# The product with w_out as four Strassen pairs in place of sixteen direct products, with the residual partly added by DMA

## The diff under test

The 16 direct products become four more pairs (OUT to OUT+3, the last one FINAL) of 7 products of 12 matmuls: each pair takes two blocks of 128 tokens and both halves of the channels. The stationary operands are now quarters of `m` and four sums of them for each pair, which pass through the ring (one ScalarE copy and one VectorE subtraction each); the moving operands are seven sums of w_out, loaded (1 MB each) into the low halves of the slots of the down projection as the last pair there frees them, summed there (four sums), and split there in high and low parts. The first two pairs run interleaved, operand by operand: (pair, product) = (OUT, 0), (OUT+1, 0), (OUT, 1), (OUT+1, 1), then products 5, 3, 2, 4, 6 of both. The residual of the first three pairs is added by a DMA of GpSimd with `accum_op=add` into the quarter in SBUF; that of FINAL is loaded and added on VectorE. Rows are scaled in place.

Order, and SyncE's loads:

```diff
+OUT_BLOCKS = ((4, 5), (6, 7), (0, 1), (2, 3))
+OUT_SLOT = {0: 0, 1: 1, 5: 2, 3: 3, 2: 4, 4: 5, 6: 6}
 ORDER += [(p, i) for p in range(2, N_PAIRS) for i in range(PRODUCTS)]
+ORDER += [(p, i) for i in (0, 1, 5, 3, 2, 4, 6) for p in LATE]
+ORDER += [(OUT + 2, i) for i in range(PRODUCTS)]
+ORDER += [(FINAL, i) for i in (0, 1, 2, 3, 5, 4, 6)]
...
+            def load_slot(slot):
+                h, n = ((0, 0), (1, 0), (1, 1), (0, 0), (1, 1), (1, 1), (1, 0))[slot]
+                sp.wait_ge(S["mm_done"], POS[LAST, slot] + 1)
+                out_operand(r_lo_f[slot][:, :, :], h, n).then_inc(out_loaded[slot], 16)
```

GpSimd:

```diff
-            def residual(v):
-                n, t = v // CHUNKS, T_ORDER[v % CHUNKS]
-                after(pool, S["z_done"], v - 1)
-                pool.dma_start(xr[:, v % 2, :], tokens[t * P:(t + 1) * P, n * HALF:(n + 1) * HALF]) \
-                    .then_inc(xr_loaded[v % 2], 16)
+            def residual(p, n, t):
+                x, rows = QUARTERS.index((n, t)), out_block(p, n)
+                if x < 3:
+                    pool.wait_ge(S["added"], ADDED[p, (11, 22, 12)[x]])
+                else:
+                    pool.wait_ge(S["c21_done"], p + 1)
+                pool.dma_start(z[p, n, t][:, :], tokens[rows * P:(rows + 1) * P, t * HALF:(t + 1) * HALF],
+                               accum_op=ALU.add).then_inc(res_added[x][p % 2], 16)
```

ScalarE (`high` fills `w_hi` of one product, `copy_*` take a finished PSUM bank, `row_left` scales and stores):

```diff
+            def out_operand_high(slot):
+                if slot < 3:
+                    act.wait_ge(out_loaded[slot], 16)
+                else:
+                    act.wait_ge(S["out_sum_made"], (1, 2, 4, 3)[slot - 3])
+                act.activation(r_hi[slot][:, :, :], r_lo_f[slot][:, :, :], ACT.Copy).then_inc(S["r_hi"], 1)
...
             during(LAST, 6)
-            m_high(6, 1)
             last_quarter(LAST)
-            for k in range(8):
-                m_high(k, 0)
...
+            p, q = LATE
+            high(POS[q, 1])
+            copy_first(p)
+            high(POS[p, 5])
+            high(POS[q, 5])
+            copy_first(q)
+            high(POS[p, 3])
+            high(POS[q, 3])
+            copy_late_fifth(p)
+            out_operand_high(3)
...
```

TensorE:

```diff
-            for v in range(2 * CHUNKS):
-                n, t = v // CHUNKS, T_ORDER[v % CHUNKS]
...
-                for k in (0, 1, 2, 3, 4, 5, 7, 6):
...
-                    ins = three(out_bank(v)[:, :], (m_hi[k][:, s], m_lo[k][:, s]),
-                                (wo_hi[n][:, k, :], wo_lo[n][:, k, :]), k == 0, k == 6)
-                ins.then_inc(S["out_mm"], 1)
+            for p, i in ORDER[N_PAIRS * PRODUCTS:]:
+                product(p, i)
```

VectorE (`low` fills `w_lo` of one product, `token_sum` makes a sum of quarters of `m`, `add_*` a quarter of the result; `use(LAST, x)` makes the last quarters of `m`):

```diff
+            def out_operand_low(slot):
+                dve.wait_ge(S["r_hi"], 14 + slot + 1)
+                dve.tensor_tensor(r_lo[slot][:, :, :], r_lo_f[slot][:, :, :], r_hi[slot][:, :, :].bitcast(F32), ALU.subtract) \
+                    .then_inc(S["r_lo"], 1)
+            def out_sum(slot):
+                dve.wait_ge(out_loaded[slot], 16)
+                v = r_lo_f[slot][:, :, :]
+                if slot in (3, 5):
+                    dve.wait_ge(S["out_b12_loaded"], 16)
+                    ins = dve.tensor_tensor(v, v, b12_out[:, :, :], ALU.subtract)
+                else:
+                    dve.wait_ge(S["out_sum_made"], 1 if slot == 4 else 2)
+                    ins = dve.scalar_tensor_tensor(v, r_lo_f[3 if slot == 4 else 4][:, :, :], -1.0, v, ALU.mult, ALU.subtract)
+                ins.then_inc(S["out_sum_made"], 1)
...
+            use(LAST, 0)
+            out_operand_low(0)
+            during(LAST, 4)
+            token_sum(OUT, S3)
+            during(LAST, 5)
+            use(LAST, 1)
+            out_operand_low(1)
+            add_12(LAST)
+            use(LAST, 2)
+            low(POS[OUT, 1])
+            token_sum(OUT, S1)
+            use(LAST, 3)
+            low(POS[OUT + 1, 1])
+            token_sum(OUT, S2)
+            token_sum(OUT, S4)
+            low(POS[OUT, 5])
+            for s in (S3, S1, S2, S4):
+                token_sum(OUT + 1, s)
+            out_operand_low(2)
+            low(POS[OUT + 1, 5])
+            add_11(OUT)
+            out_sum(3)
+            low(POS[OUT, 3])
+            out_sum(4)
+            low(POS[OUT + 1, 3])
+            out_operand_low(3)
+            add_11(OUT + 1)
+            low(POS[OUT, 2])
+            low(POS[OUT + 1, 2])
+            out_sum(6)
+            late_fifth(OUT)
+            out_operand_low(4)
+            low(POS[OUT, 4])
+            late_fifth(OUT + 1)
+            out_sum(5)
+            low(POS[OUT + 1, 4])
+            add_12(OUT)
+            out_operand_low(5)
+            low(POS[OUT, 6])
+            add_12(OUT + 1)
+            low(POS[OUT + 1, 6])
+            add_22(OUT)
+            out_operand_low(6)
+            low(POS[OUT + 2, 0])
+            add_22(OUT + 1)
...
+            add_12(FINAL)
+            add_residual(0, 1)
+            weigh_left(6)
+            scale_from_root(6)
+            write_right(6)
+            add_22(FINAL)
+            add_residual(1, 1)
+            final_quarter()
+            scale_from_root(7)
+            weigh_left(7)
+            write_right(7)
```

More of the change, by code:

```diff
@@ L85 @@
 ADD_ORDER += [(p, c) for p in range(2, N_PAIRS) for c in (11, 22, 12)]
+ADD_ORDER += [(p, c) for c in (11, 12, 22) for p in LATE]
+ADD_ORDER += [(OUT + 2, 11), (OUT + 2, 22), (OUT + 2, 12), (FINAL, 11), (FINAL, 12), (FINAL, 22)]
 ADDED = {key: n + 1 for n, key in enumerate(ADD_ORDER)}
@@ L88 @@
 COPY_ORDER += [(p, c) for p in range(2, N_PAIRS) for c in (1, 2, 5)]
+COPY_ORDER += [(p, c) for c in (1, 5, 2) for p in LATE]
+COPY_ORDER += [(p, c) for p in (OUT + 2, FINAL) for c in (1, 2, 5)]
 COPIED = {key: n + 1 for n, key in enumerate(COPY_ORDER)}
@@ L314, in hybrid_block @@
[L314 to L321, removed]
+        mm = at("mm", [P, NK, SEQ], F32, work)
@@ new lines, in hybrid_block, with behind @@
+        m = [mm[:, n, :] for n in range(NK)]
+        b12_out = at("b12_out", [P, KH, HALF], F32, side)
+        out_sums = [at(f"out_sum{n}", [P, HALF], F32, ring_at + RING * 4096 + 2048 * n) for n in range(4)]
+        out_second = at("out_second", [P, HALF], F32, ring_at + RING * 4096 + 8192)
+        out_fifth = at("out_fifth", [P, HALF], F32, ring_at + RING * 4096 + 10240)
+        fnw = at("fnw", [P, D], F32, side)
+        zsq = at("zsq", [P, HALF], F32, side + 4096)
+        def behind(n):
+            return work + (32768 + 2048 * n if n < 4 else 49152 + 2048 * (n - 4))
@@ new lines, in right_of @@
+        def right_of(k):
+            return work + 4096 * k + 2048
+        z_at = {(OUT, 0, 0): behind(0), (OUT, 0, 1): behind(1), (OUT, 1, 0): behind(2), (OUT, 1, 1): behind(3),
+                (OUT + 1, 0, 0): behind(4), (OUT + 1, 0, 1): behind(5),
+                (OUT + 1, 1, 0): right_of(0), (OUT + 1, 1, 1): right_of(1),
+                (OUT + 2, 0, 0): right_of(2), (OUT + 2, 0, 1): right_of(3),
+                (OUT + 2, 1, 1): right_of(4), (OUT + 2, 1, 0): right_of(5),
+                (FINAL, 0, 0): right_of(6), (FINAL, 0, 1): right_of(7),
+                (FINAL, 1, 1): behind(0), (FINAL, 1, 0): behind(1)}
@@ L381, in sum_made, with sums_of, tokens_of_m, in_blocks @@
         def sum_made(p, s):
+            if p >= OUT:
+                return sums_before(p) + (S3, S1, S2, S4).index(s) + 1
             return EARLY_SUMS.index((p, s)) + 1 if p < EARLY else sums_before(p) + SUM_MADE[s]
+        def sums_of(p):
+            return sums_early if p == 1 else out_sums if p in (OUT + 1, FINAL) else sums
+        def tokens_of_m(p, n, h):
+            t = out_block(p, n)
+            return mm[:, h * KH:(h + 1) * KH, t * P:(t + 1) * P]
+        def in_blocks(v):
+            return v.rearrange("p (k t) -> p k t", k=KH)
+        def m_count(p, h):
+            return max(M_MADE[k, out_block(p, 0) // 4] for k in range(h * KH, (h + 1) * KH))
+        def slot_of(p, i):
+            return OUT_SLOT[i] if p >= OUT else i
         def bank_of(p, i):
@@ L386, in bank_of @@
                 return lev
+            if p in (OUT + 1, FINAL) and i in (1, 3, 5):
+                return misc[0] if i == 1 else lev
             return acc[p % 2] if i in (0, 2, 4, 6) else acc[2] if i == 1 else acc[3]
         def quarter(p, n, t):
-            kind = PAIRS[p][0]
+            kind = kind_of(p)
+            if kind == "OUT":
+                return z[p, n, t][:, :]
             s, sm = slice(t * HALF, (t + 1) * HALF), slice(META + t * HALF, META + (t + 1) * HALF)
@@ L423, in bias_of @@
         def bias_of(p, n):
+            if p >= OUT:
+                return None
             mat, blk = PAIRS[p][1 + n]
@@ L557, in _ @@
                             load_gate(4 * (p - P_DH) + u)
-                        elif p < LAST or u < 2:
+                        else:
                             load_merge(4 * (p - P_DP) + u)
-            for n, t in enumerate(T_ORDER):
-                sp.wait_ge(S["row_right_done"], n + 1)
[L562 to L565, removed]
```

(212 more changed lines are left out.)

332 lines of the change are left out of this document (134 added, 198 removed).

## What the kernel has to compute

```python
for l in range(DEPTH):                              # DEPTH = 1
    ...
    merged = jax.nn.sigmoid(m_hg) * y_hg + jax.nn.sigmoid(m_pool) * y_pool
    z = z + (merged @ w_out[l].astype(f32)).astype(z.dtype)
return rms_norm(z, final_norm_w)[:, N_META:]        # 1024 tokens x 1024 channels, f32
```

## Where the time went without the edit

| what | value |
|---|---|
| time, median of 3 (lowest to highest) | 1047.91 us (1047.73 to 1049.25) |
| span of the profiled execution, first to last instruction | 1046.3 us |
| TensorE busy | 1025.5 us (98%) |
| VectorE busy | 779.8 us (75%) |
| ScalarE busy | 491.6 us (47%) |
| GpSimd busy | 97.9 us (9%) |
| mean granted TensorE clock | 0.998 |

### Its profile

One profiled execution on the slowest core, in us unless ns is written; L12 is line 12 of the kernel. 1 busy time (PEld: TensorE's weight loads), 2 busy tenths in 40 slices (PEclk: granted clock), 3 DMA queues, 4 the chain that ended last, 5 costly groups with the idle time before them and its releaser, 6 DMA issues.

```text
span 1046.3 us, 18490 instructions
## 1 busy us (share of the span) xinstructions
PE 1025.5 (98%) x7252; PEld 836.6 (80%) x7252; DVE 779.8 (75%) x1276; ACT 491.6 (47%) x834; POOL 97.9 (9%) x166
## 2 busy tenths in 40 slices
PE   7999999999999999999999999999999999999997
PEld 7767888888888888878888887788887887788886
DVE  7989787878786968787676877764569789989234
ACT  7764636363636363544353433444457346346222
POOL 6200000000010101010101010011100110000111
PEclk9999999999999999999999999999999999999999
DMA  7221111111120202121312122228323584455233
GB/s 276 51 81 63 42 61 42 62 37 67 24 80 21 81 22 82 41 82 52 101 41 91 61 91 81 71 96 296 116 98 101 203 319 161 165 198 173 80 101 131
DMA packets 36630, 105.65 MB, mean 101 GB/s; under 512 B 4640, under 2 KB 4640, under 8 KB 36544
## 3 DMA queue, kind: packets, MB, share of 16 engines
q1 hardware_dynamic: 22352, 66.14, 19.4%
q0 software_dynamic: 8528, 27.31, 7.2%
q10 hardware_dynamic: 5664, 11.02, 3.0%
HBM read 79.28 MB, written 25.17 MB: 100 GB/s over the span
## 4 chain that ended last, share of the span: by engine, by line
PE 80%; DVE 13%; issue 3%; ACT 2%; DMA 1%; POOL 0%; SPq 0%; DVEq 0%; ACTq 0%
PE acc L1372 59%; PE acc L1259 8%; PE levels L1425 2%; DVE w_lo L1687 2%; PE miscs L1447 1%; PE miscs L1459 1%; PE miscs L1458 1%; DVE r_lo L2240 1%; PE acc L1317 1%; PE miscs L1259 1%; PE levels L1259 1%; DVE att L1841 1%; DVE qx L1860 1%; DMA pt_in<-part_spill 1%; PE miscs L1465 1%
## 5 line engine op out<-in xcount | busy, mean ns | idle before, releaser
L1372 PE MATMUL acc<-r_hi,w_hi 128*128 128x512 f32 x1112 | 308.2, 399 | 4.6 <-ACT second L837 1.7
L1372 PE MATMUL acc<-r_lo,w_hi 128*128 128x512 f32 x1112 | 305.0, 393 | 0.5 <-DVE r_lo L2240 0.4
L1372 PE MATMUL acc<-r_hi,w_lo 128*128 128x512 f32 x1112 | 298.5, 390 | 0.5 <-DVE w_lo L1687 0.5
L1372 PEld LDWEIGHTS acc<-r_lo,w_hi 128*128 128x128 f32 x1112 | 206.5, 188 | 50.2 <-issue 4.9
L1372 PEld LDWEIGHTS acc<-r_hi,w_lo 128*128 128x128 f32 x1112 | 208.6, 188 | 45.6 <-DVE w_lo L1687 1.0
L1372 PEld LDWEIGHTS acc<-r_hi,w_hi 128*128 128x128 f32 x1112 | 201.6, 188 | 49.8 <-ACT second L837 3.1
L752 ACT ACTIVATE w_hi<-sum 128x512 fp32r<-128x512 f32 x156 | 97.8, 628 | 164.8 <-DVE sum L1721 86.2
L1687 DVE TENSOR_TENSOR w_lo<-sum,w_hi 128x512 fp32r<-128x512 f32 x156 | 106.2, 685 | 58.8 <-ACT w_hi L752 58.5
L1687 DVE TENSOR_TENSOR w_lo<-raws,w_hi 128x512 fp32r<-128x512 f32 x120 | 82.0, 686 | 57.1 <-ACT w_hi L752 57.0
L752 ACT ACTIVATE w_hi<-raws 128x512 fp32r<-128x512 f32 x120 | 74.6, 624 | 25.8 <-PE acc L1372 23.4
L837 ACT ACTIVATE second<-acc,bias 128x512 f32<-128x512 f32 x31 | 21.2, 683 | 57.7 <-PE acc L1372 57.5
(11 more groups left out here) (301 smaller groups left out, 1365.5 us busy)
## 6 DMA issues: line engine op xcount, KB each, us to landing
raws<-in_wstream SPq DMA_DIRECT2D x88, 512.0 KB, 3.6
xin<-in_x SPq DMA_DIRECT2D x8, 512.0 KB, 6.3
a_spill<-gt POOLq DMA_DIRECT2D x16, 256.0 KB, 3.5
c_spill<-pg POOLq DMA_DIRECT2D x16, 256.0 KB, 2.7
stage<-a_spill ACTq DMA_DIRECT2D x4, 1024.0 KB, 14.0
smh_spill<-zq POOLq DMA_DIRECT2D x16, 256.0 KB, 2.4
gate_in<-smh_spill SPq DMA_DIRECT2D x16, 256.0 KB, 5.6
part_spill<-zq POOLq DMA_DIRECT2D x16, 256.0 KB, 5.7
```

The lines of the kernel that those rows point to most:

```text
L1372: ins = pe.matmul(bank[:, :], weights, moving, start=n == 0 and i in (0, 1, 5 if p < EARLY else 3), stop=n == 3 * KH - 1, skip_group_check ...
```

## A guess before measuring

TensorE set the pace of the w_out product before; the change adds VectorE work that holds TensorE in the interleaved pairs. −10.9 + 9 + 2 + 2 + 0.7 = +2.8 us, so 1050.5 us, between 1042 and 1056.

## On the chip

The edit cost 2.0% of the run time.

The changed kernel takes 1068.26 us (median of 4 runs, 1068.1 to 1069.41) where the kernel before took 1048.06 in the same session: a ratio of 1.0195, 95% interval 1.0181 to 1.0209. It is slower by 20.2 us; the span of the profiled execution grew from 1046.3 to 1066.4 us.

A forecast was written before the change was run, and what follows sets the result against it.

The forecast's parts named there:

- The direction: Whole kernel: slower than before by over 0.2%, chance 0.40.
- TensorE's work falls by 48 matmuls, 10.9 us: Product with w_out: 384 matmuls become 336, so 48 × 0.227 = 10.9 us of TensorE's work leave the path.
- The two interleaved pairs lose 9 us to VectorE and 2 at their start: OUT and OUT+1: a stretch takes 38.9 us where 11 products need 29.9; the late down-projection quarter costs about 2.
- The third pair loses nothing: Third pair: the forecast's sum held no loss term for it.
- FINAL loses 2 us: Last pair: add_22 stands behind a row's whole scaling on VectorE, 4.8 us against one product of 2.72; product 6 waits 2.
- The tail grows by 0.7 us: Tail: the weighting now lies behind the scale, 0.7 us; the rest stays 6.6 us.
- The strongest rival: From the run without the residual: accumulating DMAs made the kernel slower; time falls 10 us or more, to 1058 or below.

## Afterwards

### Why the prediction was wrong

The forecast was 1050.5 us, a loss of 2.8 (on the 1047.91 us before, its sum makes 1050.7); the kernel took 1068.26, a loss of 20.2 against 1048.06. The direction, to which the forecast gave a chance of only 0.40, came out; the size did not. The new pairs of seven products run as two interleaved ones, then a third and a fourth (FINAL). Main cause: in the last two of them, scalings of finished rows, with squares between them, stand ahead of the PSUM copies and quarters of the result that TensorE waits for, in ScalarE's and VectorE's queues, which are worked off in program order. With nothing but the order of the instructions in these two queues changed, the kernel took 1053.35 us: 14.9 us of the 20.2.

- **TensorE's work falls by 48 matmuls, 10.9 us: right.** With the order mended, the third pair took 19.2 us for 84 matmuls, 0.228 us each, the price that the kernel before showed (0.227).

- **The two interleaved pairs lose 9 us to VectorE and 2 at their start: right in the sum, partly by luck.** They take 49.9 us where their matmuls need 38.1, so 11.8 us were lost against the forecast of 11. But the start lost 4.5 us for 2: a wait of 2.55 us for the last quarter of the down projection was followed by a product that took 4.45 us for 2.72, slowed by the clock, which the forecast had not counted. And the eleven products from the fourth on took 37.2 us (965.46 to 1002.67) for 29.9, a loss of 7.3 where 9 was forecast. The mechanism of this larger part holds. VectorE's chain of operations took 35.5 us (963.06 to 998.58) for 34.2, with 2.28 us for each operation of 2048 elements as before, and with one small operation more than was counted. Without the four sums of w_out the two pairs took 6.3 us less, 43.3 for 49.6, with the new order on both sides.

- **The third pair loses nothing: wrong, 4.8 us.** Its product 5 waited 2.3 us for ScalarE's copy of product 3, which stood behind two row scalings, the second of which had waited 2.35 us for GpSimd; the product behind the gap took 4.22 us for 2.72.

- **FINAL loses 2 us: wrong, 13.5 us, the largest miss.** The forecast looked at VectorE's order alone, and there at one operation, the quarter that product 6 waits for; that wait came as said (1.97 us). It counted nothing for ScalarE, whose busy share was 47%. But ScalarE's copy of product 3, whose bank product 5 overwrites, stood behind two row scalings. Each of them waits for a mean from VectorE and a power from GpSimd, and the second of those means stood on VectorE behind a low part whose high part ScalarE made only behind the first scaling. That was a gap of 7.26 us in which VectorE was busy for 2.9 us and ScalarE for 3.7. With ScalarE's order alone mended, the gap fell to 0.7 us and 8.5 us came back (1059.73 us), but the wait for the quarter on VectorE grew from 2.0 to 6.1 us: VectorE's order held TensorE as well.

- **The half clock was not forecast at all.** Behind the gap of 7.26 us the granted clock was 0.50, 1.2 GHz, and the next product took 5.28 us for 2.72: 2.6 us more. Together with the slow products behind the gaps of 2.3 us in the third pair and 2.55 us in the interleaved pairs, 1.5 and 1.7 us, this makes 5.8 us, which are part of the losses above. With the order mended, the clock was 1.00 in both last pairs. The Trainium skill, TensorE: Matmul & The Clock Gate, section "What's actually happening", says the same in general: the array is throttled to 1.2 GHz by default and activity releases it to 2.4; the trace agrees, with 0.50 behind the gap and 1.00 later.

- **The tail grows by 0.7 us: right**, 7.2 us for 6.6.

The strongest rival was the residual: its accumulating DMAs, and the late loads of x for FINAL. With the whole residual left out, in the changed kernel's own order, the time was 1062.91 us, 5.4 us less, and a gap of 6.1 us stayed ahead of FINAL's product 5. These DMAs lengthen the chain; they do not make it.

Where the expected gain went, in one sum: 10.9 us saved, 30.1 us lost in the four pairs (11.8 + 4.8 + 13.5), about 1 us because they start later (952.8 for 951.8), 0.6 us in the tail, against 0.8 us that the direct product had itself lost (87.9 us for 384 x 0.2267 = 87.1): -10.9 + 30.1 + 1.1 + 0.6 - 0.8 = 20.1 us, the growth of the span. With the order mended and the four sums left out, the time was 1047.27 us, level with before (ratio 1.0001, 0.9991 to 1.001). Still open is how the late start of the second product (2.2 us of waiting in that run too) and the remaining lateness of the operands could be mended; that was not tried.

### What to carry to other kernels

Where several engines hand work around in a ring, cost each engine's queue in program order, not by its busy share: for every release that TensorE waits for, list what stands ahead of it in its engine's queue, and what those instructions wait for in turn. Work that nothing else waits for (scalings, squares, stores) belongs behind the copies that free a bank; a round trip over VectorE and GpSimd, made twice ahead of such a copy, left a gap of 7.3 us here, and the slow clock behind it cost 2.6 more. And saved matmuls are worth their time only while VectorE can feed the rest: here 336 matmuls with their sums and splits had VectorE busy for 46.0 of 49.9 us in the first two pairs, where the direct product had left it idle for more than half of the whole stretch (36.8 of 86.6 us busy).

### What the runs showed of the hardware

In the changed kernel the granted clock of TensorE was at half (1.2 GHz) in matmuls behind gaps of 2.3, 2.6 and 7.3 us: 0.54, 0.50 and 0.50 in stretches of about 3 us. The length of the gap alone did not decide it: in the run without the sums of w_out, in the changed kernel's order, a gap of 2.31 us ahead of the third pair's product 5 was followed by a product of 2.89 us (1013.37 to 1016.26), where the same gap in the changed kernel, 2.32 us, was followed by one of 4.22 us (1019.33 to 1023.55). Timelines of TensorE, the run without the sums first:

```profile
1013.37 1.21 PE L1563 MATMUL acc<-r_hi,w_hi 128*128 128x512 f32 x4 [2.31 <-ACT fifth L962]
```

```profile
1019.33 1.21 PE L1566 MATMUL acc<-r_hi,w_hi 128*128 128x512 f32 x4 [2.32 <-ACT fifth L962]
...
1023.55 1.33 PE L1566 MATMUL acc<-r_hi,w_hi 128*128 128x512 f32 x4
```

Shorter gaps were followed by slow matmuls too. With only the order of the last two pairs changed, a gap of 1.87 us was followed by a product of 2.85 us (958.15 to 961.00), and one of 1.89 us in the same execution by a product of 4.46 us (990.37 to 994.83):

```profile
958.15 1.20 PE L1566 MATMUL acc<-r_hi,w_hi 128*128 128x512 f32 x4 [1.87 <-ACT mm L962]
...
990.37 1.61 PE L1566 MATMUL acc<-r_hi,w_hi 128*128 128x512 f32 x4 [1.89 <-ACT second L962]
```

At half clock, groups of four matmuls of 512 columns start 1.71 us apart (1047.56 and 1049.27 in the changed kernel), 427 ns each; at full clock 0.907, 227 ns each. The Trainium skill, TensorE: Matmul & The Clock Gate, section "Wait — 56ns, not 53.3ns?", gives 426.7 and 215.7 ns; the first agrees, and for the second the measured 227 ns decides for this kernel's fp32r matmuls.
